# Mixer and mixture-of-experts layer: both halves of the token gather at the head of a pair

**Profile.** How to read it: one execution, slowest core, us unless ns; L and a number is a source line. 1 busy time by engine, 2 the same in 40 slices (tenths; PEclk the granted TensorE clock), 3 DMA queues, 4 the chain that set the end, 5 groups by cost and what they waited for, 6 DMA issues and landing times.

```text
span 1385.6 us, 14006 instructions
## 1 busy us (share of the span) xinstructions
PE 1331.6 (96%) x5590; PEld 621.6 (45%) x5590; DVE 416.1 (30%) x798; ACT 161.9 (12%) x289; POOL 12.4 (1%) x26
## 2 busy tenths in 40 slices
PE   5999999999989999999999999999999999999997
PEld 1786458888443333333333333433343333333332
DVE  4079993893421021121112022110201031021103
ACT  3202005130120010001001000010100011010000
POOL 0000010000000000000000000000000000000000
PEclk9999999999979999999999999999999999999999
DMA  9945133797468999999999999999999899999991
GB/s 360 386 168 177 61 126 107 284 359 287 186 284 369 361 422 421 402 407 421 420 379 424 420 403 401 422 420 366 420 421 414 355 422 421 395 407 420 421 388 57
DMA packets 85249, 477.57 MB, mean 345 GB/s; under 512 B 3952, under 2 KB 4624, under 8 KB 36064
## 3 DMA queue, kind: packets, MB, share of 16 engines
q1 hardware_dynamic: 84160, 473.48, 84.9%
q0 software_dynamic: 1056, 3.64, 0.8%
HBM read 476.06 MB, written 1.05 MB: 344 GB/s over the span
## 4 chain that ended last, share of the span: by engine, by line
PE 89%; DVE 4%; ACT 3%; issue 2%; DMA 1%; SPq 0%; DVEq 0%; ACTq 0%
PE bank L1065 31%; PE bank L1113 17%; PE bank L788 10%; PE bank L1127 5%; PE bank L987 5%; PE bank L999 4%; PE bank L954 3%; PE bank L797 3%; PE bank L974 2%; ACT area_sb L1327 2%; DVE area_sb L1855 2%; PE bank L717 1%; PE bank L836 1%; PE bank L827 1%; DVE area_sb L1864 1%
## 5 line engine op out<-in xcount | busy, mean ns | idle before, releaser
L1065 PE MATMUL bank<-ring_sb,area_sb 128*64 128x512 f32 x1536 | 352.6, 609 | 11.5 <-ACT area_sb L1327 11.5
L1065 PEld LDWEIGHTS bank<-ring_sb,area_sb 128*64 128x64 f32 x1536 | 107.1, 140 | 226.5 <-issue 216.8
L788 PE MATMUL bank<-area_3h_sb,ring_sb 128*128 128x256 f32 x704 | 153.9, 379 | 0.0
L788 PEld LDWEIGHTS bank<-area_3h_sb,ring_sb 128*128 128x128 f32 x704 | 133.1, 190 | 19.6 <-issue 1.1
L1113 PE MATMUL bank<-ring_sb,area_sb 128*64 128x512 f32 x640 | 140.5, 593 | 0.0
L1879 DVE TENSOR_TENSOR area_sb<-area_sb,bank 128x512 f32<-128x512 f32 x64 | 44.1, 688 | 284.2 <-PE bank L1127 284.2
L1855 DVE TENSOR_SCALAR area_sb<-bank 128x512 f32<-128x512 f32 x32 | 22.0, 688 | 316.4 <-PE bank L1065 316.4
L1065 PE MATMUL bank<-area_sb 128*64 128x512 f32 x512 | 114.7, 595 | 0.0
L1327 ACT ACTIVATE area_sb<-bank 128x512 f32<-128x512 f32 (+1 forms) x80 | 42.3, 549 | 525.5 <-PE bank L987 441.9
L1886 DVE TENSOR_TENSOR area_sb<-bank,area_sb 128x512 f32<-128x512 f32 x32 | 22.1, 692 | 215.0 <-PE bank L1113 215.0
L1113 PEld LDWEIGHTS bank<-ring_sb,area_sb 128*64 128x64 f32 x640 | 45.3, 137 | 87.8 <-issue 86.8
(11 more groups left out here) (246 smaller groups left out, 851.1 us busy)
## 6 DMA issues: line engine op xcount, KB each, us to landing
ring_sb<-w_gu SPq DMA_DIRECT2D x96, 2048.0 KB, 15.7
ring_sb<-w_down SPq DMA_DIRECT2D x40, 2048.0 KB, 14.6
area_sb<-w_gu SPq DMA_DIRECT2D x32, 2048.0 KB, 17.1
area_sb<-w_down SPq DMA_DIRECT2D x16, 2048.0 KB, 9.2
ring_sb<-w_in SPq DMA_DIRECT2D x14, 2048.0 KB, 11.9
ring_sb<-w_ada SPq DMA_DIRECT2D x12, 2048.0 KB, 10.5
area_3h_sb<-w_down SPq DMA_DIRECT2D x8, 2048.0 KB, 24.5
ring_sb<-w_branch SPq DMA_DIRECT2D x3, 2048.0 KB, 11.2
```

The source lines that it names most:

```text
L788: ins = pe.matmul(b[:, m * SEQ:(m + 1) * SEQ], w[:, k, (m0 + m) * P:(m0 + m + 1) * P], hT[:, k, :], start=k == 0, stop=k == KT - 1)
L1065: ins = pe.matmul(bank[n][r, :], xT[:, k, r], w[:, e, n * 512:(n + 1) * 512], start=False, stop=k == KT - 1, skip_group_check=True)
```

**Timings so far.**

| what | value |
| --- | --- |
| median of three runs | 1383.08 us |
| profiled execution's own span | 1385.6 us |
| TensorE matmuls busy | 1331.6 us (96%) |
| VectorE busy | 416.1 us (30%) |
| ScalarE busy | 161.9 us (12%) |
| queue of the weights, share of 16 DMA engines | 84.9% |
| TensorE in the chain that ended last | 89% |

**Task.**

```python
def moe(h, w_r, b_r, w_gu, b_gu, w_dn, b_dn):
    ...
    logits = (t @ w_r + b_r).astype(jnp.float32)
    top_v, top_i = lax.top_k(logits, TOP_K)
    top_w = jax.nn.softmax(top_v, axis=-1)
    comb = jnp.sum(jax.nn.one_hot(top_i, N_EXPERTS, dtype=jnp.float32) * top_w[..., None],
                   axis=1).astype(t.dtype)

    def body(e, acc):
        gu = t @ w_gu[e] + b_gu[e]
        g, u = jnp.split(gu, 2, axis=-1)
        g = jnp.minimum(g, SWIGLU_LIMIT)
        u = jnp.clip(u, -SWIGLU_LIMIT, SWIGLU_LIMIT)
        hdn = (u + 1.0) * (g * jax.nn.sigmoid(SWIGLU_ALPHA * g))
        y = hdn @ w_dn[e] + b_dn[e]
        return acc + comb[:, e][:, None] * y

    out = lax.fori_loop(0, N_EXPERTS, body, jnp.zeros_like(t))
```

**Change tried.** Program order on TensorE: the second half of the gather, which stood between the second and the third weight chunk, now follows the first half. In the order of the two shared banks, the second gather of pair b precedes the first addition of pair a.

```diff
-MISC += [("gather_b0", "act"), ("add_a0", "dve"), ("gather_b1", "act")]
-MISC += [(f"add_a{i}", "dve") for i in (1, 2, 3)]
+MISC += [("gather_b0", "act"), ("gather_b1", "act")]
+MISC += [(f"add_a{i}", "dve") for i in range(4)]
...
-                gather(i, s, b, 0)
+                for g in range(2):
+                    gather(i, s, b, g)
                 for k in range(KT):
-                    if k == 2:
-                        gather(i, s, b, 1)
                     if k % 4 == 0:
                         wait_misc_out(pe, i, f"gather_{s}{k // 4}")
```

**Estimate beforehand.** The prediction took TensorE to set the time where the change acts, with weight transfers waiting for it. From 1383.1 us it took 11.5 us of waits and gave about half a microsecond back: 1372 us, in 1365 to 1379.

**After the run.** Faster: a run takes 1.3% less time than it did.

The changed kernel takes 1366.34 us (median of 4 runs, 1364.18 to 1367.95) against 1383.91 us for the kernel before in the same session (4 runs): 17.6 us less, a ratio of 0.9873 with a 95% interval of 0.9854 to 0.9892. It is faster by 1.3%.

A forecast was written before the change was run, and what follows sets the result against it.

The forecast's parts named there:

- hidden wait: Before each pair's first expert matmul: the second gather, 2.05 us, covers ScalarE's 0.7 us copy; 11.5 us saved over 16 pairs.
- the half microsecond that the forecast gave back: Over the whole kernel: about half a microsecond of the 11.5 us saving returned here and there, giving 1372 us.
- No new wait for a bank or for the additions: Shared banks: pair before's additions follow in the same two banks, asked for at the same places; no new wait seen.
- The weight transfers would take up the shift of the slots: Expert loop: first two weight slots free 1.35 us later per pair, others 0.7 us earlier; idle transfer time absorbs it.
- a low stretch at 1.3 us: Pair b gather: low clock makes it 3.38 us instead of 2.05; stretches moved, added or removed shift time 1.3 us each.
- The forecast's way to a slower end: Low clock holds for all successive gathers: 32 us more over 8 bodies, less 11.5, 1403 us; slower by over 0.5%: 0.06.

**Why the prediction was right.**

**What the change removes.** The prediction said that the first expert matmul of each pair waits some 0.7 us for ScalarE's copy of the first gathered half, that the second gather (2.05 us) covers it, and that this makes 11.5 us over 16 pairs. This hidden wait is the main cause of the measured 17.6 us (1383.91 to 1366.34 us): it is worth 12.7 us. With the two gathers left together and only that wait put back, by gathering the half that is needed first as the second one, the kernel took 1378.85 us, against 1366.34 us for the change; the stretch from a pair's gather to its turn transposes grew by 0.83 us in pair a and 0.76 us in pair b, 8 x 1.59 = 12.7 us. Making the copy twice lengthened the wait in the kernel before from 11.5 to 21.6 us, and gave no wait in the changed kernel.

**The term that was mis-sized.** 11.5 us was too little, and the half microsecond that the forecast gave back is shown by no run: from the start of a pair's gather to its turn transposes, the trace after is 1.18 us shorter in pair a and 0.80 us in pair b, 8 x (1.18 + 0.80) = 15.8 us. Two things were missing in the term. First, a wait costs more than the idle time listed: 0.83 us from start to start where the row says 0.77, 12.7 us in all instead of 11.5. The Trainium skill (TensorE: Matmul & The Clock Gate, "Step-by-step: what each phase is for") says that the drain of one matmul overlaps the fill of the next, and that an isolated one can't hide its drain; the 0.06 us here agree with that in kind. Second, two gathers side by side are shorter than two apart: 3.84 us for both, against 2.05 us and 1.99 us from start to start, and an interruption of the expert matmuls fewer. With the gathers together and the wait kept, pair a's stretch was 25.35 us instead of 25.70, and pair b's, at full clock, 30.10 instead of 30.44: 5.5 us over the eight bodies. Of this 3.1 us are left after the change, because one low stretch of the clock falls in each pair b: before, its end fell in the wait and cost nothing there (the gather took 3.38 us instead of 2.05), and now all of it falls in work (5.47 us instead of 3.84), which takes back 8 x 0.30 = 2.4 us.

**What it said would not happen.** No new wait for a bank or for the additions: right, the list of waits after has none, and with the new bank order and the second gather only one weight chunk earlier, so that the wait stays, the kernel took 1382.83 us against 1383.63. The weight transfers would take up the shift of the slots: right, TensorE waits for none of them in the loop, and a body at like clock moves its weights at 421 GB/s instead of 410.

**The clock.** The prediction priced a low stretch at 1.3 us by the one gather it had read, and left open whether more or fewer would come. That gather is a cheap place for one, as a wait follows. In the two gathers of pair b after the change it costs 1.63 us, and in the down matmuls 1.7 us: the first 16 records after the hidden activations take 5.34 us at a granted clock of 0.68 and 3.65 us at 1.00. The estimate (1 - mean clock) x span gives 58.2 us for the profiled execution before (0.042 x 1385.6) and 53.2 us for the one after (0.039 x 1363.5); so these two spans differ by 22.1 us, more than the medians. Of the 17.6 us between the medians 15.8 us are found in the stretches, and 1.8 us are left for the clock, the start of the loop and noise together. Executions of like clock say that the clock is the small part: at 0.960, four of the kernel before, from a later session, took 1383.98 to 1384.85 us, and two of the changed one 1367.32 and 1367.95, 16.0 to 17.5 us less.

**The other side.** The forecast's way to a slower end, that the low clock holds for all gathers that follow each other, did not come: in seven of the eight bodies both gathers of pair a take some 3.84 us together, at full clock (6.63 us in the first). In pair b they take 5.47 us in a window with a granted clock of 0.68, so one low stretch falls there as before, where the first gather alone took 3.38 us, and it does not spread to a second one. The predicted 1372 us stood above the result by a third of the gain, and the range of 1365 to 1379 us held it by 1.3 us.

**What to carry to other kernels.**

Where a product is copied out by another engine before TensorE can go on, put the next independent piece behind it that is at least as long as the copy and its semaphores; here a 1.9 us gather hides 0.8 us, and hid even two copies when the copy was made twice. Price such a wait by the distance between two starts around it, against a stretch without it, not by the listed idle time alone: here 12.7 us against 11.5. And before a change of under 1% is believed or dropped, compare like pieces at like granted clock: the same change made in pair a alone brought 5 us more than its stretches explain, and putting the bias rows into the gap took the same wait away and gained nothing in the median, since the clock and 3.6 us of newly exposed work ate it, though it was 8.6 us faster at a like clock of 0.962.

**What the runs showed of the hardware that was not expected.**

TensorE's clock is a cost of its own size in a kernel where TensorE is 96% busy, and it moves with the order of the work. A view of windows of after, on the gathers of pair b, the first down matmuls and the scatter at the body's end:

```profile
810.00:815.40 5.40, 5.40 (x33) 5.28 (x32) 0.00 (x0) 0.60 (x1) 0.00 (x0) 0.68 1.01 422
851.80:856.90 5.10, 5.10 (x17) 1.44 (x17) 2.12 (x5) 0.00 (x0) 0.00 (x0) 0.70 1.01 422
871.60:877.00 5.40, 5.40 (x9) 1.88 (x8) 2.06 (x3) 0.00 (x0) 0.00 (x0) 0.68 1.02 423
```

By the granted clock, between its two levels, each of the three is part at 1.2 and part at 2.4 GHz, and TensorE is busy throughout. What stands before them is light work: the bias rows, with 6 of 128 rows in use, before the gather and close before the scatter; two bias matmuls, four transposes and the 0.72 us wait for ScalarE before the down matmuls. When the bias rows were moved behind the gather, the scatter took 3.98 us instead of 5.40, and pair a's head, at full clock before, had low stretches instead. Not every such place is followed by one: the down matmuls of pair a in the same body of after (from 791.73 us), behind the same bias matmuls, transposes and wait, take 3.65 us at full clock. The Trainium skill (TensorE: Matmul & The Clock Gate, "What's actually happening") says that the throttled state is the default and that activity releases it; the low stretches behind light work agree with it, though no run here takes the cause apart. Why one body gets more of them than the next was not taken apart: bodies of the same code took 118.9 to 122.5 us after the change.
